# Norm, residual, second norm and turn run tile by tile beside the neighbouring matmuls; rotary halves exchanged by transfers

**Trace summary.** How to read it: one execution, slowest core, us unless ns; L and a number is a source line. 1 busy time by engine, 2 the same in 40 slices (tenths; PEclk the granted TensorE clock), 3 DMA queues, 4 the chain that set the end, 5 groups by cost and what they waited for, 6 DMA issues and landing times.

```text
span 3102.1 us, 30601 instructions
## 1 busy us (share of the span) xinstructions
PE 2540.1 (82%) x12210; PEld 2084.4 (67%) x12210; DVE 1104.8 (36%) x1637; ACT 495.2 (16%) x936; POOL 1050.6 (34%) x617
## 2 busy tenths in 40 slices
PE   2996346748749999999993999885948999999995
PEld 2974244537638878878872788674736888888884
DVE  5225864543252222222227320465152222222224
ACT  2110003451220000000003100344030000000001
POOL 3233253001253443334417333200135334543333
PEclk9998678978969999999996999997968999999997
DMA  4113012000141111111114111200032111111113
GB/s 135 55 41 28 13 22 91 1 4 14 40 145 43 52 55 41 41 42 61 57 39 127 51 38 45 82 1 8 0 122 82 41 41 59 51 55 41 41 41 115
DMA packets 159578, 159.92 MB, mean 52 GB/s; under 512 B 26424, under 2 KB 126776, under 8 KB 159440
## 3 DMA queue, kind: packets, MB, share of 16 engines
q1 hardware_dynamic: 133664, 138.67, 14.5%
q10 hardware_dynamic: 25776, 19.25, 2.6%
HBM read 135.64 MB, written 21.07 MB: 51 GB/s over the span
## 4 chain that ended last, share of the span: by engine, by line
PE 68%; ACT 4%; POOL 4%; DVE 4%; issue 3%; DMA 2%; SPq 0%; ACTq 0%; POOLq 0%; DVEq 0%
PE ps L217 20%; PE ps L218 20%; PE ps L219 20%; PE ps L1054 3%; PE ps L1084 2%; POOL hbuf L447 2%; PE ps L1070 2%; ACT ex L1131 2%; DVE xs_b L352 1%; DVE xl L361 1%; PE ps L384 1%; DMA res_b<-h 1%; PE ps L1059 0%; PE ps L1741 0%; PE ps L1702 0%
## 5 line engine op out<-in xcount | busy, mean ns | idle before, releaser
L211 POOL TENSOR_TENSOR wh<-raw,ones 128x512 fp32r<-128x512 f32 x108 | 117.5, 1088 | 843.1 <-PE ps L219 792.0
L1363 DVE TENSOR_TENSOR mlp_f<-mlp_f,ps 128x1024 f32<-128x1024 f32 x44 | 53.7, 1222 | 848.2 <-PE ps L219 848.2
L1271 POOL TENSOR_TENSOR mlp_w2h<-mlp_raw,ones 128x1024 fp32r<-128x1024 f32 x44 | 83.3, 1894 | 789.4 <-PE ps L219 707.0
L217 PE MATMUL ps<-xh,mlp_w0h 128*128 128x512 f32 x704 | 276.6, 393 | 34.9 <-POOL mlp_w0l L1274 27.2
L1374 DVE TENSOR_TENSOR hbuf<-hbuf,ps 128x1024 f32<-128x1024 f32 x176 | 215.0, 1221 | 248.2 <-PE ps L219 248.2
L217 PE MATMUL ps<-mlp_w2h,mlp_fh 128*128 128x512 f32 x704 | 276.1, 392 | 7.4 <-issue 7.4
L218 PE MATMUL ps<-mlp_w2l,mlp_fh 128*128 128x512 f32 x704 | 275.7, 392 | 0.0
L219 PE MATMUL ps<-mlp_w2h,mlp_fl 128*128 128x512 f32 x704 | 275.7, 392 | 0.0
L218 PE MATMUL ps<-xl,mlp_w0h 128*128 128x512 f32 x704 | 275.5, 391 | 0.0
L219 PE MATMUL ps<-xh,mlp_w0l 128*128 128x512 f32 x704 | 275.3, 391 | 0.0
L217 PE MATMUL ps<-xh,mlp_w1h 128*128 128x512 f32 x704 | 274.0, 389 | 0.0
(11 more groups left out here) (368 smaller groups left out, 4996.9 us busy)
## 6 DMA issues: line engine op xcount, KB each, us to landing
mlp_raw<-in_w_ffn_in SPq DMA_DIRECT2D x44, 512.0 KB, 4.8
raw<-in_w_in SPq DMA_DIRECT2D x72, 256.0 KB, 2.9
h<-hbuf SPq DMA_DIRECT2D x24, 512.0 KB, 5.0
res_b<-h SPq DMA_DIRECT2D x24, 512.0 KB, 4.1
mlp_raw<-in_w_gate SPq DMA_DIRECT2D x22, 512.0 KB, 4.6
mlp_raw<-in_w_up SPq DMA_DIRECT2D x22, 512.0 KB, 5.1
mlp_raw<-in_w_down SPq DMA_DIRECT2D x22, 512.0 KB, 4.0
mlp_raw<-in_w_ffn_out SPq DMA_DIRECT2D x22, 512.0 KB, 4.5
```

The source lines that it names most:

```text
L211: nc.gpsimd.tensor_tensor(split(wh), r, one, ALU.mult).then_inc(w_hi, 1)
L217: pe.matmul(out, lhs[0], rhs[0], start=first, stop=False)
L1271: nc.gpsimd.tensor_tensor(self.sh[j][:, b, :], self.raw[:, j, :], ones[:, 0:1].broadcast_to([P, D]), ALU.mult).then_inc(self.s[f"hi{j}"], 1)
```

**Starting point.**

| what | value |
|---|---|
| time, median of 3 | 3115.48 us (3112.09 to 3117.68) |
| the profiled execution | 3103.94 us, span 3102.1 us |
| PE busy | 2540.1 us (82%) |
| VectorE busy | 1104.8 us (36%) |
| GpSimd busy | 1050.6 us (34%) |
| ScalarE busy | 495.2 us (16%) |

**Task.**

```python
# x: 1024 tokens x 1024; two blocks one after the other, all float32
h = rms_norm(h_res, pre_mix_g)                  # block 1; 16 meta tokens stand ahead of x
proj = h @ w_in                                 # q1 q2 k1 k2 v u; rotary on the first 16 of each 64 columns of q, k
o = rms_norm(diff_attention(q1, q2, k1, k2, v, lam), subln_g) * (1 - lam_init)
y = rms_norm(gated(s5_ssm(u)), ssm_out_g)
mix = concat([o, y]) @ w_out
h_res = h_res + rms_norm(mix, post_mix_g)       # "post 0"
h = rms_norm(h_res, pre_ffn_g)
h_res = h_res + rms_norm((silu(h @ w_gate) * (h @ w_up)) @ w_down, post_ffn_g)    # "post 1"
# block 2 has the same frame: n = _rmsnorm(h, pre_mix_gain), proj = n @ w_in_2, spatial gating and
# forgetting attention, w_out_2 with "post 2", an MLP of the same size with "post 3"
```

**Patch.**

`post` and `turn_h` become one class, `Pass`, whose steps are called one tile at a time. In the second half of each output projection, ScalarE, VectorE and GpSimd work on tile i-1 to i-3 while TensorE projects tile i, and TensorE transposes tile i-3 between two projection steps. The last four transposes are interleaved with the first hidden block of the MLP, which runs in two halves of 512 tokens; the first MLP weights are loaded and split meanwhile. After the first MLP the same steps run beside its last down products and beside the second in-projection, whose first 8 steps need one tile each; the forget gates come after these. The last pass runs beside the last down products. The residual addition goes from GpSimd to VectorE, and roots are taken for one tile at a time. The rotary halves are exchanged by four transfers per 128 x 1040 or 128 x 1024 block, each of 8 rows, instead of matmuls. The order of the two turns after the second attention is swapped, and buffers and weight slots are laid out anew.

```diff
@@ -387,67 +367,113 @@
                     n += 1
...
+        def pool_root(self, pool, i, col, squares, rooted):
+
+            pool.wait_ge(squares, self.tiles(i + 1))
+            nc.gpsimd.tensor_scalar(tmpa[:, i, col:col + 1], stat[:, i, col:col + 1], EPS, None, ALU.add)\
+                .then_inc(root_eps, 1)
             eps_added[0] += 1
             pool.wait_ge(root_eps, eps_added[0])
-            nc.gpsimd.tensor_tensor(rst[:, i:e, 0:1], tmpa[:, i:e, 0:1], bc(mhalf[:, 0:1], 1, e - i), ALU.pow)\
-                .then_inc(self.rooted, 1)
...
+        def dve_norm(self, v, i):
+            v.wait_ge(self.rooted, self.tiles(i + 1))
+            v.scalar_tensor_tensor(self.m[:, i, :], self.m[:, i, :], rst[:, i, 0:1], self.gain[:, 0:D],
+                                   ALU.mult, ALU.mult).then_inc(self.normed, 1)
+
+        def dve_res(self, v, i):
+            v.wait_ge(self.res_in[i % 2], 16 * (self.tiles(i) // 2 + 1))
+            v.wait_ge(self.normed, self.tiles(i + 1))
+            v.tensor_tensor(self.m[:, i, :], self.m[:, i, :], self.res[:, i % 2, :], ALU.add).then_inc(self.h, 1)
+
+        def dve_scale(self, v, i):
+            v.wait_ge(self.rooted2, self.tiles(i + 1))
+            if self.tiles(i) >= 2:
+                v.wait_ge(self.turned, 2 * self.tiles(i - 1))
+            v.scalar_tensor_tensor(self.xs[:, i % 2, :], self.m[:, i, :], rst[:, i, 1:2], self.turn_gain[:, 0:D],
+                                   ALU.mult, ALU.mult).then_inc(self.scaled, 1)
+
+        def dve_lo(self, v, i):
+            c = slice(i * P, (i + 1) * P)
+            for b in range(2):
+                k = slice(4 * b, 4 * b + 4)
+                v.wait_ge(self.hi, 2 * self.tiles(i) + b + 1)
+                v.tensor_tensor(self.x[1][:, k, c], ps[:, self.banks[i][b], :].rearrange("p (k c) -> p k c", k=4),
+                                self.x[0][:, k, c].bitcast(F32), ALU.subtract).then_inc(self.lo, 1)
+
+        def pe_turn(self, pe, i):
+            pe.wait_ge(self.scaled, self.tiles(i + 1))
+            for b in range(2):
+                bank = self.banks[i][b]
+                used = [2 * j + c for j in range(i + 1) for c in range(2) if self.banks[j][c] == bank and 2 * j + c < 2 * i + b]
+                if used:
+                    pe.wait_ge(self.lo, 2 * self.tiles(0) + used[-1] + 1)
+                for k in range(4):
+                    t = pe.transpose(ps[:, bank, k * P:(k + 1) * P],
+                                     self.xs[:, i % 2, (4 * b + k) * P:(4 * b + k + 1) * P], ident[:, :])
+                t.then_inc(self.turned, 1)
+
+        def x_ready(self, pe, i):
+            pe.wait_ge(self.lo, 2 * self.tiles(i + 1))
 
     stored = [0]
     loads = {}
...
+    def sp_rope(sp):
+
+        sp.wait_ge(rope_clear, 1)
+        for n, (t, m, w, pos, step) in enumerate(rope_jobs):
+            sp.wait_ge(emptied[step % 2], step // 2 + 1)
+            if n >= 1:
+                sp.wait_ge(rope_free, n)
+            for r in (0, ST):
+                sp.dma_start(rope_t[r:r + HR, 0:w], t[r + HR:r + 2 * HR, m, :]).then_inc(rope_in, 16)
+                sp.dma_start(rope_t[r + HR:r + 2 * HR, 0:w], t[r:r + HR, m, :]).then_inc(rope_in, 16)
 
...
+        v.drain().then_inc(rope_clear, 1)
+        for n, (t, m, w, pos, step) in enumerate(rope_jobs):
+            v.wait_ge(rope_in, 64 * (n + 1))
+            v.tensor_tensor(rope_t[:, 0:w], rope_t[:, 0:w], rope_s[:, pos:pos + w], ALU.mult).then_inc(rope_ts, 1)
+            v.tensor_tensor(t[:, m, 0:w], t[:, m, 0:w], rope_c[:, pos:pos + w], ALU.mult).then_inc(rope_c1, 1)
             v.wait_ge(rope_ts, n + 1)
             v.wait_ge(rope_c1, n + 1)
-            v.tensor_tensor(t[:, m, a:a + w], t[:, m, a:a + w], rope_t[:, n % 2, 0:w], ALU.add)
+            v.tensor_tensor(t[:, m, 0:w], t[:, m, 0:w], rope_t[:, 0:w], ALU.add).then_inc(rope_free, 1)
 
 
     us = at("us", [P, GR, NCH], F32, O_X)
...
+        def pe_half(self, pe, j, h):
+
+            c = slice(h * HALF, (h + 1) * HALF)
+            for k in range(KT_D):
+                w = (self.sh[j][:, 0, k * P:(k + 1) * P], self.sl[j][:, 0, k * P:(k + 1) * P])
+                mm = three(pe, ps[:, 2 * j + h, :], w, (self.x[0][:, k, c], self.x[1][:, k, c]),
+                           k == 0, k == KT_D - 1)
+            return mm
+
+        def pe_first(self, pe, turns, out_emptied):
+
+            turns.pe_turn(pe, 4)
+            self.wait(pe, "ready1", 2)
+            self.wait(pe, "prod", 1)
+            turns.x_ready(pe, 3)
+            self.pe_half(pe, 1, 0)
+            turns.pe_turn(pe, 5)
+            out_emptied(pe)
+            self.wait(pe, "ready0", 2)
+            self.wait(pe, "silu", 1)
+            self.pe_half(pe, 0, 0)
+            turns.pe_turn(pe, 6)
+            turns.pe_turn(pe, 7)
+            turns.x_ready(pe, 7)
+            self.pe_half(pe, 1, 1).then_inc(self.s["up"], 1)
+            self.pe_half(pe, 0, 1).then_inc(self.s["gate"], 1)
 
...
@@ -1337,7 +1395,9 @@
             self.pe_hidden(pe, NF - 2, 0)
             self.pe_down(pe, NP - 2, (NP - 2) % 3)
             self.pe_hidden(pe, NF - 1, 1)
-            self.pe_down(pe, NP - 1, (NP - 1) % 3)
+            for i in range(NT):
+                self.pe_down_tile(pe, NP - 1, (NP - 1) % 3, i)
+                after_tile(pe, i)
 
...
-    def pe_out(pe, base, units, xa, xb, apart):
+    def pe_out(pe, base, units, xa, xb, apart, turns):
 
         for h in range(2):
             for i in range(NT):
...
@@ -1530,42 +1588,98 @@
                         pe.drain().then_inc(w_free, 1)
                     return mm
                 pe_step(pe, n, work)
+                if h == 1 and i >= 3:
+                    if i < NT - 1:
+                        turns.pe_turn(pe, i - 3)
...
+    def act_beside_out(act, n, base, empty):
+
+        for i in range(NT + 3):
+            if i < NT:
+                empty(i)
+                step = base + NT + i
+                act.wait_ge(emptied[step % 2], step // 2 + 1)
+                post[n].act_sq(act, i)
+            if 0 <= i - 3:
+                post[n].act_hi(act, i - 3)
+            if 0 <= i - 1 < NT:
+                post[n].act_sq2(act, i - 1)
+
+    def dve_beside_out(v, n, total):
+
+        loaded(v, "gb_b", n + 1)
+        loaded(v, "gb_c", n + 1)
+        for i in range(NT + 3):
+            if total and i < NT:
+                total(i)
+            if 0 <= i - 1 < NT:
+                post[n].dve_norm(v, i - 1)
+                post[n].dve_res(v, i - 1)
+            if 0 <= i - 2 < NT:
+                post[n].dve_scale(v, i - 2)
+            if 0 <= i - 3:
+                post[n].dve_lo(v, i - 3)
+
+    def pool_beside_out(pool, n, mlp):
+
+        mlp.pool_credit(pool)
+        first = len(stream) if n else N_BLOCK1
+        pool.wait_ge(w_free, first - 8)
+        mlp.pool_split(pool, 0, 0, 0, True)
+        mlp.pool_split(pool, 0, 0, 1, True)
+        for i in range(NT + 1):
+            if i < NT:
+                post[n].pool_root1(pool, i)
+            if i >= 1:
+                post[n].pool_root2(pool, i - 1)
+        pool.wait_ge(w_free, first)
+
+    def sp_beside_out(sp, n, mlp):
+
+        for j in (0, 1):
+            mlp.sp_load(sp, 0, j)
+        for i in range(2):
+            post[n].sp_res(sp, i)
+        mlp.sp_load(sp, 0, 2)
+        for j in (0, 1):
+            mlp.sp_load(sp, 1, j)
+        for i in range(NT):
+            post[n].sp_store(sp, i)
+            if i + 2 < NT:
+                post[n].sp_res(sp, i + 2)
 
 
     K = {n: i + 1 for i, n in enumerate((
-        "turn1", "in1", "ssm", "att1", "turn_o", "glu", "split_y", "out1", "post0",
-        "post1", "qkv2", "att2", "turn_a", "turn_b", "out2", "post2",
-        "post3"))}
...
+                pool_weights(pool, u, u + 1)
+                u += 1
+            if i < NT:
+                post[1].pool_root1(pool, i)
+            if i >= 2:
+                post[1].pool_root2(pool, i - 2)
+        pool.wait_ge(mlp1.s["down"], mlp1.total["down"])
+        pool_weights(pool, u, len(stream))
+        pool_beside_out(pool, 2, mlp2)
+        mlp2.pool(pool)
+        for i in range(NT):
+            post[3].pool_root1(pool, i)
 
...
+        done()
+        pe_out(pe, OUT1_0, U_O1, (oth, otl), (gyh, gyl), True, post[0])
+
+        def turn_0(pe, i):
+            if i == NT - 2:
+                post[1].pe_turn(pe, 0)
+
+        mlp1.pe(pe, post[0], out_emptied(OUT1_0), turn_0)
+        post[1].pe_turn(pe, 1)
+        post[1].x_ready(pe, 0)
         xk = [(xh[:, c, :], xl[:, c, :]) for c in range(KT_D)]
 
...
         def mix(pe, j):
 
+            if j + 2 < NT:
+                if j + 2 <= 3:
+                    mlp1.acc_done(pe, NT - 4 + j + 2)
+                post[1].pe_turn(pe, j + 2)
+            if j + 1 < NT:
+                post[1].x_ready(pe, j + 1)
+            if j == NT:
...
+        dve_beside_out(v, 0, lambda i: dve_out_sum(v, OUT1_0, scale_y, 1, i))
         mlp1.dve(v, link)
-        do_post(1)
```

(244 more changed lines are left out.)

495 lines of the change are left out of this document (166 added, 329 removed).

**Outcome.** New time over old: 0.9303, so faster.

The changed kernel takes 2899.41 us (median of 4, 2895.89 to 2899.69) against 3116.36 us before: a ratio of 0.9303, interval 0.9287 to 0.932. The profiled execution took 2899.69 us, with a span of 2897.9 us.

What follows compares the result with a forecast made beforehand. No engine bounds the kernel where the change acts: TensorE waits for a chain over all eight tiles. Gains of 48 + 48 + 48 + 16 + 14 = 174 us give 2942 us, range 2905 to 2995 us.

Steps and rivals of the forecast that it cites:

- The sum of 174 us: Time regained over the whole kernel: 48 + 48 + 48 + 16 + 14 = 174 us.
- each gap gives back about 48 us: After each output projection about 48 us of TensorE's idling is regained; after the first MLP 48 of 52 us.
- the transposes left at 15 us: After an output projection, TensorE's transposes remain, at 15 us for eight tiles.
- The stall at the seam: After an output projection, the last tile's chain of some 16 to 20 us still stalls TensorE some 8 us.
- the five of the forecast: At an output projection, the transposes of five tiles move between projection steps.
- VectorE at over 8 us per tile: In the passes, a tile could cost VectorE over 8 us against 7.4 us of TensorE, trimming the gain.
- Rotary matmuls: The 40 matmuls of the rotary exchange, about 0.3 to 0.45 us each beyond their pipelining, go for 14 us.
- The tail: The kernel's end keeps the last tile's chain and its store, and loses about 16 us.
- The strongest way to slower: In three passes each tile's five-engine chain runs alone, about 17 us per tile, ending near 3170 us; slower 0.02.

**Why the prediction missed its range.**

The prediction was 2942 us in a range of 2905 to 2995 us; the measured 2899.41 us lies 5.6 us under it. The direction and the mechanism were right. The sum of 174 us was too small: the medians differ by 217 us.

**The main cause** is the one foreseen: TensorE no longer stands still while norm, residual addition, second norm and scaling run over all eight tiles. From the first output projection to the second attention, and over the second output projection with its MLP, its idle time fell from 187.1 us (63.4 + 63.1 + 60.6) to 35.5 us (11.3 + 14.2 + 10.0). With the two passes at the output projections put behind them again, and all else as changed, the two stretches grew by 31.1 and 36.4 us (2962.9 us in all); with the pass after the first MLP put behind its last down product, by 41.9 us (2942.7 us). That is 109 of the 173 us of these three stretches. The rest belongs to what came with it. Early MLP weights account for at least 5 us at each output projection, measured with the passes already put behind and the first load issued behind the last tile's store. The kernel before issued it later still, and its TensorE waited 13.7 and 13.5 us for the first split block. The addition on VectorE alone, in the kernel before, gave 21.5 us over all four passes. The forget gates' new place took a TensorE wait of 10.0 us out of the trace, but no run tried it alone. What the merging of both norms into one loop gave was not isolated.

**The step that failed: 48 us given back at each of the three seams, after the two output projections and after the first MLP ("each gap gives back about 48 us"), with the transposes left at 15 us.** It counted regained idle time alone, and that came out nearly as counted, at 52.1, 48.9 and 50.6 us. What it put at nothing is that the same matmuls also become shorter: busy time fell by 6.1, 9.6 and 6.1 us, 21.8 us that the sum did not have. Most of this is in the transposes. The 64 of each seam took 14.6, 15.8 and 14.5 us in the kernel before and 9.3, 8.5 and 8.4 us in the changed kernel, 18.7 us less. The 15 us had been read in a gap with a mean clock of 0.54, which between the two levels of 1.2 and 2.4 GHz is mostly the lower one. That the clock makes the difference shows inside the changed kernel: the eight transposes of the first tile, after a wait of 5.5 us, took 1.97 us at a granted clock of 0.50, those of the next two tiles 1.03 and 1.04 us at 1.00. Put back behind the projection, the 64 took 15.8 us. The Trainium skill ("TensorE: Matmul & The Clock Gate", Part 1: The HAM clock gate) says that "the default state is throttled, and activity releases the throttle", and the trace agrees: 0.54 in the gap, where TensorE was busy 15.4 of 73 us, and 1.00 beside the matmuls from 815 to 850 us.

**The stall at the seam, put at 8 us** for the last tile's chain: 11.3 us of idling in the whole stretch of the first output projection and its MLP (10.0 us in the second), and not for the reason given, so that the size came near by luck. The longest wait, 5.5 us, is for the first tile: GpSimd splits two MLP weight blocks from 787.6 to 796.3 us before it takes its first root, so the first norm starts at 797.3 us. For the last tile's chain TensorE waited 0.5 and 1.4 us; another 2.6 us went to the activation of the first hidden block. Four tiles' transposes ran between projection steps, not the five of the forecast; the other four ran beside the first hidden block.

**VectorE at over 8 us per tile:** wrong, harmlessly. It took 0.75 + 1.28 + 1.23 + 1.46 + 2 x 0.68 = 6.1 us in the first pass. The forecast had carried over a norm and a scaling of 2.32 and 1.79 us that were slow because GpSimd added beside them; with only that addition moved to VectorE they took 1.28 us. The Trainium skill ("GPSIMD Engine Reference", Specifications) gives GpSimd's SBUF interfaces as shared with VectorE, with contention for instructions that have two SBUF inputs; the norm has two, and the trace agrees with 2.32 against 1.28 us.

**Rotary matmuls, put at 14 us:** 18 to 20 us. With the exchange by matmuls put back into the changed kernel, the in-projection's stage ended 17.9 us later and the first attention began 19.5 us later. The forecast priced the matmuls alone. TensorE's idle time in the in-projection's stretch, with the three VectorE instructions behind the last exchange in it, is another 2.3 us longer with the matmuls (3.9 against 1.6 us); the rest of the difference stays open.

**The tail, put at 16 us:** 17.8 us. The strongest way to slower, every tile's chain running alone, did not come: TensorE waited for scaled tiles 7.6 us in all, against 129.2 us before.

**Outside the sum.** The terms of the two traces add up to 204 us: 173.4 at the three seams, 17.8 in the tail, 20.9 up to the first attention, less 7.5 because the first attention took 181.1 us in place of 173.6. The timed medians differ by 217 us, as the profiled execution of the kernel before took 3103.94 us, 12.4 us under its own median. Without the 21.8 us of shorter matmuls, or without these 12.4 us, the time would have lain in the range. The first attention shows one reason why an execution can lie off: with the same instructions it took 173.6, 174.2 and 174.5 us at a mean clock of 0.94 to 0.95 in three profiles, and 180.7 to 182.8 us at 0.89 to 0.92 in four others, with the rotary exchange in either form. It can account for some 7 of the 12.4 us, which is not shown, as the other executions have no trace; the other 5 us stay open. A range around the profiled time should have had room for this.

**What to carry to other kernels.**

Where the matmul engine waits for a normalisation over all tiles, run that chain tile by tile between the matmuls on both sides, and price two gains: the idle time that goes, and the matmuls and transposes that leave a stretch at the lower clock. Do not carry an instruction's duration into a new place when something else ran beside it: look for a row of the same instruction without that neighbour. Look at what stands ahead of the short operations that release the first tile on the same engine: here 8.7 us of weight splits did (another order was not tried).

**What the runs showed of the hardware that was not expected.**

A 128 x 1024 float32 norm on VectorE took 2.32 us while GpSimd added tiles of the same size, and 1.28 us without, so that GpSimd's addition of 2.84 us cost VectorE about 1 us as well. A weight split on GpSimd did the same: the last scaling of a pass took 2.75 us beside it in the changed kernel, and 1.28 us in the run that put the splits behind the pass.

The first attention runs in one of two lengths, 174 or 181 to 183 us, by the clock that TensorE was granted in it, in executions of kernels that are the same up to there. TensorE's idle time in it was 51 to 52 us in all seven profiles; only its busy time differed, 123 us or 128 to 132 us.
